# A 512-token layer stack: the recurrence's triangular inverse on packed 32x32 blocks, with some work and some loads moved

## The chip, the cores and the metric

The kernel runs on one core of a Trainium2 chip. Its time is the device time of one execution in microseconds. TensorE (PE) multiplies matrices, with its weight loads shown as PEld; VectorE (DVE), ScalarE (ACT) and GpSimd (POOL) work element by element; SyncE (SP) issues most of the transfers.

## The reference

One sequence of 512 tokens with 1024 features goes through three layers in float32. The first layer has a latent attention (8 heads) and an RWKV-7 recurrence (8 heads of 64) side by side, an output projection, and a mixture of 32 experts, of which each token takes two of one group. The other two layers have differential attention, retention, a short convolution, gates and a feed-forward block. The part around the change is the recurrence. For each head, with a state S of 64x64, each token computes

```
sa    = S @ (-kk_t)
S     = S * d_t + outer(sa, b_t) + outer(v_t, k_t)
y_t   = S @ r_t
```

## The kernel before

Features or tokens lie on the 128 partitions. The recurrence works in blocks of 64 tokens (NCH = 8 blocks) and on two heads at a time (c = 0 to 3, one head on each half of the partitions). For each c there is a preparation, `rwkv_prepare`, without the state, and then a scan over the 8 blocks, `rwkv_scan`, which carries the state ST. All four engines run the same list of parts, `rwkv_order`, each in its own function (`rwkv_pe`, `rwkv_act`, `rwkv_dve`), and wait for each other by semaphores. The preparation of c + 1 is woven with the scan of c: `STEPS_BEHIND` names the parts behind which one step or state of the scan stands. So the first preparation runs without a scan, and the last scan without a preparation; between the last scan's steps stand pieces of the output projection ("early", L1038).

Inside a block the tokens depend on each other, which takes the inverse of a unit triangular 64x64 matrix for each head and block, 16 for each c. The parts:

- "first" and "second" (L946) make products of decayed keys and queries for 16 blocks, "masks" and "others" cut them to triangles on DVE. `PRODUCTS` has five of them, each in two banks.
- The inverse starts with the 2x2 blocks of the diagonal and doubles them at the levels 2, 4, 8, 16, 32. Each level has a "cross" (one job, `block_products`, L1063, of 16 products of 64x64, then DVE multiplies the result with the level's mask into XX) and a "grow" (two jobs iy and iz, whose results DVE adds to the inverse TI and its transpose TT; one job at the last level).
- "hats", "bonus", "turned" and "keyed" make the other factors; KV is the keyed values. "read" (L984) multiplies TI with TKA into RD, which ACT copies.
- A scan's "step" (L999 to L1014) starts the state's and the output's sums, multiplies TI with KV (L1007) and adds RD times the state (L1011); DVE copies that to US. "state" (L1022, L1027) multiplies US into the next state and the output. "mean", "spread" and "output" normalize and gate the result into H.

The 8 PSUM banks are given out in turn to the jobs in the order of `job_names`; a job waits until its bank's job before has been taken. POOL adds the early projections to X (L1956). Behind the last scan come the last slice of the projection (L836), the router, a scatter of the tokens to sorted rows (L1964), and the experts in pairs: gate and up (L1803), turning the next pair's rows (L901), combining the pair before (L1783, L1784), and down (L1831). Their weights come through `fill_gates` (L2946, three buffers) and `fill_down` (L2952, two) on SP's queue, each behind a wait for its buffer; the sorted rows come back on the same queue (L3005, L3016). Helpers record every DVE and ACT operation under their own line: L534 is tensor_tensor, L540 scalar_tensor_tensor, L544 and L548 activations.

Of the kernel before, what the change touches and what calls it, by code (L numbers as in the profile page):

```python
# [22 lines left out]
P = 128  # L23
# [42 lines left out]
MASKS = ["upper", "upper_eq", "lower", "lev1", "lev1T", "lev2", "lev4", "lev8", "lev16", "lev32", "eye"]  # L66
EARLY_COLS = [("perm96", 128)] + [(name, 64) for name in MASKS] + [
    ("causal", 512), ("scan_keep", 512), ("inv_freq", 1), ("iota32", 32), ("iota4", 4), ("spare_row", 8), ("row_index", NPAIR), ("row_names", P), ("filling", 124)]
# [79 lines left out]
PRODUCTS = {"abT": ("AT", "BT"), "ab": ("BT", "AT"), "ak": ("KT", "AT"), "br": ("BT", "RT"), "kr": ("KT", "RT")}  # L148

# [101 lines left out]
def rwkv_jobs(part, c, n):  # L251
# [3 lines left out]
    if part == "latent":  # L255
        return [f"wp{c}"] if n[0] == 0 else []
    blocks = [f"m{x}{c}_{hh}" for x in PRODUCTS for hh in range(2)]
# [4 lines left out]
            "read": [f"rta{c}_{pp}" for pp in range(2)],  # L262
            "step": [f"cu{c}_{n}", f"cy{c}_{n}"] + ([f"cs{c}_{n}"] if n < NCH - 1 else []), "state": [],
# [84 lines left out]
def build(nc, ts_, out):  # L348
# [45 lines left out]
    with ExitStack() as ctx:  # L394
# [205 lines left out]
        names += [f"{n}{q}" for q in range(2) for n in ("RT", "TKV", "TKB", "TKK", "TI", "MB", "MR", "KV", "RD", "BON", "G")]  # L600
# [305 lines left out]
        def rwkv_pe(pe, part, c, n):  # L906
# [29 lines left out]
            elif part in ("first", "second"):  # L936
                pe.e.wait_ge(*pe.nth("factors" if part == "first" else "late_factors", c + 1))
                for x, (l_, r_) in list(PRODUCTS.items())[0:2] if part == "first" else list(PRODUCTS.items())[2:]:
                    left, right = W[l_], W[f"RT{q}"] if r_ == "RT" else W[r_]
                    pss = [bank_of(f"m{x}{c}_{hh}") for hh in range(2)]  # L940
                    for hh in range(2):
                        pe.e.wait_ge(*pe.emptied(f"m{x}{c}_{hh}"))
                    for i_ in range(NT):
                        for pp in range(2):
                            for hh in range(2):
                                i = mm(pss[hh][halves_[pp], 64 * i_:64 * i_ + 64], left[halves_[hh], tk(2 * i_ + pp)],  # L946
                                       right[halves_[hh], tk(2 * i_ + pp)], start=True, stop=True)
                                if i_ == NT - 1 and pp == 1:
                                    i.then_inc(pe.fills(f"m{x}{c}_{hh}"), 1)
# [2314 lines left out]
```

## Time and profile before

| | us |
|---|---|
| median of 3 runs | 2321.38 (2315.29 to 2324.45) |
| the profiled execution | 2318.21 |
| its span in the trace | 2316.4 |
| its mean granted clock | 0.991 |

The span is what the profiler saw from the first to the last instruction; the execution's own time has 1.8 us more around it. Times in the trace count from the span's start. Busy times of PE are modelled at their ends, so a busy PE need not be PE at its peak. A row of PE counts records, of which a float32 matmul has two. "Idle before" names what released the engine.

### The profile page before, as it was taken

Reading aid. Unit: us, or ns where it says so; the run is one execution under the profiler, and the core shown is the slowest. Engines: PE = TensorE matmul, PEld = TensorE weight load, DVE = VectorE, ACT = ScalarE, POOL = GpSimd, SP = SyncE. Lnnn points to the kernel's source line nnn. Section 1 sums busy time; section 2 is a strip of 40 time slices with the busy share of each in tenths; the row PEclk is TensorE's granted clock in tenths of the full one; section 3 lists DMA queues with packets and bytes.
Section 4 is the critical chain, followed back from the end, with each engine's and each line's share of the span. In section 5 each row is a group of like instructions: output and inputs, shape, how many; then the busy total and the mean of one; then the engine's idle time right before and its main releaser. Section 6 shows DMA issues by size and latency. Waiting matters only on the chain.

```text
span 2316.4 us, 31205 instructions
## 1 busy us (share of the span) xinstructions
PE 2247.0 (97%) x12630; PEld 1662.3 (72%) x12630; DVE 1324.1 (57%) x2207; ACT 758.8 (33%) x1200; POOL 716.3 (31%) x331
## 2 busy tenths in 40 slices
PE   8989889989999999999999999999999999999999
PEld 3555566744444886688888888888767887888887
DVE  6775666456565478743567674114875345766700
ACT  3555222231111445422333332233443234333311
POOL 4320000110000341244444444444223444444443
PEclk9999999999999999999999999999999999999999
DMA  4253000289998431133333332223222333333322
GB/s 180 73 132 89 27 3 2 75 341 409 420 420 358 151 91 55 55 100 95 97 92 100 99 93 75 98 99 114 64 64 75 99 100 92 95 97 100 91 97 85
DMA packets 78863, 289.70 MB, mean 125 GB/s; under 512 B 7232, under 2 KB 8640, under 8 KB 78208
## 3 DMA queue, kind: packets, MB, share of 16 engines
q1 hardware_dynamic: 75808, 281.43, 36.0%
q0 software_dynamic: 1152, 4.19, 0.5%
q8 instruction: 102, 1.67, 0.3%
q10 hardware_dynamic: 1760, 2.06, 0.3%
q14 instruction: 41, 0.34, 0.0%
HBM read 277.90 MB, written 18.15 MB: 128 GB/s over the span
## 4 chain that ended last, share of the span: by engine, by line
PE 87%; DVE 7%; issue 2%; ACT 1%; DMA 1%; SPq 1%; POOL 0%; DVEq 0%; another core or an unknown queue 0%; ACTq 0%
PE bank L2256 13%; PE bank L2257 13%; PE bank L2258 13%; PE bank L1803 4%; PE bank L2415 3%; PE bank L2417 3%; PE bank L2416 3%; DVE arena L534 3%; PE bank L1063 2%; PE bank L2241 2%; PE bank L2243 2%; PE bank L2242 2%; PE bank L1831 2%; DVE arena L540 2%; PE bank L693 1%
## 5 line engine op out<-in xcount | busy, mean ns | idle before, releaser
L1976 POOL TENSOR_TENSOR ring_low<-ring,W_high 128x1024 fp32r<-128x1024 f32 x252 | 607.6, 2411 | 1079.6 <-ACT W_high L544 1079.6
L544 ACT ACTIVATE W_high<-ring 128x1024 fp32r<-128x1024 f32 x264 | 279.8, 1060 | 846.1 <-PE bank L2258 543.4
L2256 PE MATMUL bank<-H_high,W_high 128*128 128x512 f32 x1408 | 555.0, 394 | 0.4 <-DVE arena L540 0.4
L2257 PE MATMUL bank<-H_low,W_high 128*128 128x512 f32 x1408 | 548.9, 390 | 0.0
L2258 PE MATMUL bank<-H_high,ring_low 128*128 128x512 f32 x1408 | 548.8, 390 | 0.0
L2256 PEld LDWEIGHTS bank<-H_high,W_high 128*128 128x128 f32 x1408 | 264.6, 188 | 70.0 <-issue 14.8
L2258 PEld LDWEIGHTS bank<-H_high,ring_low 128*128 128x128 f32 x1408 | 264.7, 188 | 55.6
L2257 PEld LDWEIGHTS bank<-H_low,W_high 128*128 128x128 f32 x1408 | 264.7, 188 | 55.0 <-issue 1.4
L534 DVE TENSOR_TENSOR arena<-bank,root 128x512 f32<-128x512 f32 x116 | 79.7, 688 | 199.0 <-PE bank L2258 198.7
L540 DVE SCALAR_TENSOR_TENSOR arena<-arena 128x512 f32<-128x512 f32 (+2 forms) x64 | 118.0, 1844 | 99.0 <-ACT arena L548 98.6
L544 ACT ACTIVATE arena<-bank 128x512 f32<-128x512 f32 (+5 forms) x189 | 81.4, 449 | 262.6 <-PE bank L1027 73.6
L534 DVE TENSOR_TENSOR arena<-arena 128x512 f32<-128x512 f32 (+5 forms) x181 | 158.5, 878 | 8.0 <-DMA arena<-in_p 3.9
L540 DVE SCALAR_TENSOR_TENSOR X<-bank,X 128x512 f32<-128x512 f32 x32 | 22.1, 692 | 214.9 <-PE bank L2417 201.2
L2415 PE MATMUL bank<-arena_split,W_high 128*128 128x512 f32 x352 | 137.0, 389 | 0.1
L2417 PE MATMUL bank<-arena_split,ring_low 128*128 128x512 f32 x352 | 136.9, 389 | 0.0
L2416 PE MATMUL bank<-arena_split,W_high 128*128 128x512 f32 x352 | 136.9, 389 | 0.0
L540 DVE SCALAR_TENSOR_TENSOR arena<-arena,bank 64x64 f32<-64x64 f32 (+2 forms) x112 | 52.8, 474 | 136.5 <-ACT arena L548 78.9
L540 DVE SCALAR_TENSOR_TENSOR arena<-arena,p 128x512 f32<-128x512 f32 x104 | 106.3, 1022 | 40.8 <-ACT arena L548 39.0
L548 ACT ACTIVATE arena<-arena 128x512 f32<-128x512 f32 (+3 forms) x182 | 110.0, 618 | 50.2 <-DVE arena L534 15.4
L2241 PE MATMUL bank<-arena_split,W_high 128*128 128x512 f32 x256 | 99.8, 390 | 2.8 <-DVE arena_split L534 2.8
L2243 PE MATMUL bank<-arena_split,ring_low 128*128 128x512 f32 x256 | 99.6, 389 | 0.0
L2242 PE MATMUL bank<-arena_split,W_high 128*128 128x512 f32 x256 | 99.6, 389 | 0.0
(305 smaller groups left out, 3357.2 us busy)
## 6 DMA issues: line engine op xcount, KB each, us to landing
ring<-in_stream SPq DMA_DIRECT2D x287, 512.0 KB, 3.6
arena<-in_stream SPq DMA_DIRECT2D x22, 2048.0 KB, 20.9
arena<-in_stream SPq DMA_DIRECT2D x18, 1024.0 KB, 17.5
ring<-in_stream SPq DMA_DIRECT2D x5, 2048.0 KB, 19.5
H<-in_stream SPq DMA_DIRECT2D x5, 2048.0 KB, 23.0
sorted_x<-in_zero_row SPq DMA_DIRECT2D x4, 2048.0 KB, 13.9
arena<-sorted_x SPq DMA_DIRECT2D x15, 512.0 KB, 19.4
cst<-in_stream SPq DMA_DIRECT2D x7, 1024.0 KB, 18.5
```

Source lines behind the costliest of these rows:

```text
L534: return V.tensor_tensor(o, a, b, op)
L540: return V.scalar_tensor_tensor(out=o, in0=a, scalar=s, in1=b, op0=op0, op1=op1)
L544: return S.activation(o, i, f)
L1976: return G.tensor_tensor(ring_low[:, slot, :], ring[:, slot, :], W_high[:, s % 2, :].bitcast(F32), ALU.subtract)
L2241: mm(bank_of(job)[:, :], wh[:, k, :], high, start=k == ks[0], stop=False)
L2242: mm(bank_of(job)[:, :], wh[:, k, :], low, start=False, stop=False)
L2256: mm(ps[:, :], wh[:, k, :], H_high[:, k, :], start=k == 0, stop=False)
L2257: mm(ps[:, :], wh[:, k, :], H_low[:, k, :], start=False, stop=False)
L2258: i = mm(ps[:, :], wl[:, k, :], H_high[:, k, :], start=False, stop=k == KD - 1)
L2415: mm(ps[:, :], wh[:, t_ % TPS, :], high, start=k == 0, stop=False)
L2416: mm(ps[:, :], wh[:, t_ % TPS, :], low, start=False, stop=False)
L2417: i = mm(ps[:, :], wl[:, t_ % TPS, :], high, start=False, stop=k == KF - 1)
```

## The change

The inverse works on the 32x32 blocks of the diagonal alone, packed: four of them stand on the four quarters of the partitions, so that the tiles are 128x256 in place of 128x512 and each of `block_products` runs 32 products of 32x32 (four tiles of the array at once). "first" makes the diagonal blocks of both triangles and the off-diagonal ones by themselves (bank f holds two halves, bank g one), and ACT copies the lower ones (MT, MTX). At level 32 the two halves of each 64x64 are joined: cross uses MTX, grow writes both sides, and ACT and DVE put the pieces into TI. The product of TI with the keyed values, which each step did, is done once in "read" for all blocks (riv); a step's DVE copy becomes an addition, and step 0 has no product of its own. The products "ak" and "br" share a bank.

Besides: the arena's tiles are put in another order, and the early projections go to four slices of the weights w1; POOL's additions of m = 4 to 7 wait for the last "output"; the weights of pair 0 and the small table `before` are loaded in parts from the end of the third scan on (`cy2_7`, `rta3_1`, `cy3_7`), not after the last; and in the experts' loop the sorted rows are asked for ahead of the gates. The later layers' semaphores "Ly" and "Lhid" become one, "Lhalves", with the same counts. The masks' table has the same length as before.

```diff
+SHARED = {"abT": ("f", 0), "ab": ("g", 0), "ak": ("s", 0), "br": ("s", 256), "kr": ("t", 0)}
...
-    blocks = [f"m{x}{c}_{hh}" for x in PRODUCTS for hh in range(2)]
+    blocks = [f"b{x}{c}_{hh}" for x in "fgst" for hh in range(2)]
...
-            "read": [f"rta{c}_{pp}" for pp in range(2)],
-            "step": [f"cu{c}_{n}", f"cy{c}_{n}"] + ([f"cs{c}_{n}"] if n < NCH - 1 else []), "state": [],
+            "read": [f"rta{c}_{pp}" for pp in range(2)] + [f"riv{c}"],
+            "step": ([f"cu{c}_{n}"] if n else []) + [f"cy{c}_{n}"] + ([f"cs{c}_{n}"] if n < NCH - 1 else []), "state": [],
...
-        names += [f"{n}{q}" for q in range(2) for n in ("RT", "TKV", "TKB", "TKK", "TI", "MB", "MR", "KV", "RD", "BON", "G")]
+        scanned, kept = ["RT", "TKV", "TKB", "TKK", "TI", "MB", "MR", "KV", "RD"], ["BON", "G"]
+        names += [f"{n}1" for n in kept + scanned] + [f"{n}0" for n in scanned + kept]
...
-        W.update(YB=W["GS"], MT=W["LW"], TT=W["A"], TKA=W["KK"], KH=W["KK"], KT=W["KP"], BT=W["B"], XX=W["SQ"], MK=W["RS"],
+        W.update(YB=W["GS"], MT=W["LW"][:, 0:256], MTX=W["LW"][:, 256:512], TT=W["A"][:, 0:256], TP=W["A"][:, 256:512], TKA=W["KK"], KH=W["KK"], KT=W["KP"], BT=W["B"], XX=W["SQ"][:, 0:256], MK=W["RS"],
...
-        EARLY_OUT = [W["ENL"], W["EL"], W["ELX"], W["KP"]]
+        EARLY_OUT = [w1[:, TPS * P + 512 * i:TPS * P + 512 * i + 512] for i in range(4)]
...
+        quarters = [slice(32 * n, 32 * n + 32) for n in range(4)]
+
+        def packed(hh, i_):
+
+            return slice(128 * hh + 32 * i_, 128 * hh + 32 * i_ + 32)
...
-                for x, (l_, r_) in list(PRODUCTS.items())[0:2] if part == "first" else list(PRODUCTS.items())[2:]:
+                if part == "first":
+                    for hh in range(2):
+                        pe.e.wait_ge(*pe.emptied(f"bg{c}_{hh}"))
+                        pe.e.wait_ge(*pe.emptied(f"bf{c}_{hh}"))
+                    for b, left, right, other, at_ in (("g", W["BT"], W["AT"], 0, 0), ("f", W["AT"], W["BT"], 0, 0), ("f", W["AT"], W["BT"], 1, 128)):
+                        for i_ in range(NT):
+                            for n_, rows in enumerate(quarters):
+                                for hh in range(2):
+                                    of = [64 * (2 * i_ + n_ // 2) + 32 * ((n_ + x) % 2) for x in (0, other)]
+                                    i = mm(bank_of(f"b{b}{c}_{hh}")[rows, at_ + 32 * i_:at_ + 32 * i_ + 32], left[halves_[hh], of[0]:of[0] + 32],
+                                           right[halves_[hh], of[1]:of[1] + 32], start=True, stop=True)
+                                    if i_ == NT - 1 and n_ == 3 and (b, other) != ("f", 0):
+                                        i.then_inc(pe.fills(f"b{b}{c}_{hh}"), 1)
+                for x, (l_, r_) in () if part == "first" else list(PRODUCTS.items())[2:]:
...
                 pe.e.wait_ge(*pe.emptied(f"ix{c}_{n}"))
+                if n == 2:
+                    pe.e.wait_ge(*pe.nth("lower_in", 2 * c + 2))
                 pe.e.wait_ge(*pe.nth("tinv", c + 1)) if n == 2 else pe.e.wait_ge(*pe.taken(f"iy{c}_{n // 2}"))
-                i = block_products(bank_of(f"ix{c}_{n}"), W["MT"], W[f"TI{q}"])
+                ps = bank_of(f"ix{c}_{n}")
+                if n < 32:
+                    i = block_products(ps, W["MT"], W["TP"])
+                else:
+                    for hh, i_, pp in itertools.product(range(2), range(NT), range(2)):
+                        low, at_ = quarters[2 * pp + 1], packed(hh, i_)
+                        i = mm(ps[quarters[2 * pp], at_], W["MTX"][low, at_], W["TP"][low, at_], start=True, stop=True)
...
-                i = block_products(bank_of(f"iy{c}_{n}"), W["TT"], W["XX"])
+                ps = bank_of(f"iy{c}_{n}")
+                if n < 32:
+                    i = block_products(ps, W["TT"], W["XX"])
+                else:
+                    for hh, i_, n_ in itertools.product(range(2), range(NT), range(4)):
+                        rows, at_ = quarters[n_], packed(hh, i_)
+                        i = mm(ps[rows, at_], W["TT"][rows, at_], cc("eye", rows) if n_ % 2 else W["XX"][rows, at_], start=True, stop=True)
...
+                pe.e.wait_ge(*pe.nth("left_in", c + 1))
...
+                pe.e.wait_ge(*pe.emptied(f"riv{c}"))
+                pe.e.wait_ge(*pe.taken(f"rwk{c}"))
+                for hh in range(2):
+                    for i_ in range(NT):
+                        for tp in halves_:
+                            i = mm(bank_of(f"riv{c}")[tp, fe(hh, i_)], W[f"TI{q}"][tp, blk(hh, i_)], W[f"KV{q}"][tp, fe(hh, i_)], start=True, stop=True)
+                i.then_inc(pe.fills(f"riv{c}"), 1)
...
-                pe.e.wait_ge(*pe.emptied(f"cu{c}_{n}"))
-                for hh in range(2):
-                    i = mm(ps[tp, halves_[hh]], W[f"TI{q}"][tp, blk(hh, i_)], W[f"KV{q}"][tp, fe(hh, i_)],
-                           start=n == 0 or hh == 0, stop=True, skip_group_check=True)
                 if n:
+                    pe.e.wait_ge(*pe.emptied(f"cu{c}_{n}"))
                     pe.e.wait_ge(*pe.taken(f"cs{c}_{n - 1}"))
-                    i = mm(ps[tp, 0:P], W[f"RD{q}"][:, tk(n)], W["ST"], start=False, stop=True, skip_group_check=True)
-                i.then_inc(pe.fills(f"cu{c}_{n}"), 1)
-                if n:
+                    mm(bank_of(f"cu{c}_{n}")[tp, 0:P], W[f"RD{q}"][:, tk(n)], W["ST"], start=True, stop=True).then_inc(pe.fills(f"cu{c}_{n}"), 1)
...
-                pe.e.wait_ge(*pe.taken(f"cu{c}_{n}"))
+                pe.e.wait_ge(*pe.taken(f"cu{c}_{n}" if n else f"riv{c}"))
+                us = W["US"] if n else W[f"KV{q}"]
...
-            for hh in range(2):
-                for i_ in range(NT):
-                    for tp in halves_:
-                        i = mm(ps[tp, blk(hh, i_)], left[tp, blk(hh, i_)], right[tp, blk(hh, i_)], start=True, stop=True)
+            for hh, i_ in itertools.product(range(2), range(NT)):
+                for rows in quarters:
+                    at_ = packed(hh, i_)
+                    i = mm(ps[rows, at_], left[rows, at_], right[rows, at_], start=True, stop=True)
...
+            elif part == "masks":
+                for hh in range(2):
+                    sc.e.wait_ge(*sc.filled(f"bf{c}_{hh}"))
+                    both = W["LW"].rearrange("p (x h w) -> p x h w", x=2, h=2)
+                    act_(both[:, :, hh, :], bank_of(f"bf{c}_{hh}")[:, 0:256].rearrange("p (x w) -> p x w", x=2), ACT.Copy).then_inc(sc.tells("lower_in"), 1)
...
+            elif part == "grow" and n == 16:
+                sc.e.wait_ge(*sc.taken(f"iy{c}_16"))
+                act_(sides(W[f"TI{q}"])[:, :, 0, :], c32(W["TP"]), ACT.Identity, scale=cc("upper_side")).then_inc(sc.tells("left_in"), 1)
...
+                sc.e.wait_ge(*sc.filled(f"riv{c}"))
+                act_(W[f"KV{q}"], bank_of(f"riv{c}")[:, :], ACT.Copy).then_inc(sc.takes(f"riv{c}"), 1)
...
+                def levelled(b, o, mask, hh):
+
+                    return tt(c32(o[:, 128 * hh:128 * hh + 128]), c32(bank_of(f"b{b}{c}_{hh}")[:, 0:128]), over32(mask, NT), ALU.mult)
...
+                        dv.e.wait_ge(*dv.filled(f"bg{c}_{hh}"))
+                        levelled("g", w["TP"], "lev1", hh).then_inc(dv.takes(f"bg{c}_{hh}"), 1)
...
+                        dv.e.wait_ge(*dv.taken(f"bg{c}_{hh}"))
+                    tt(c32(w["TP"]), c32(w["TP"]), over32("eye", NCH), ALU.add).then_inc(dv.tells("tinv"), 1)
...
-                    tt(c64(w[f"TI{q}"]), c64(w[f"TI{q}"]), over("eye", NCH), ALU.add).then_inc(dv.tells("tinv"), 1)
+                        dv.e.wait_ge(*dv.nth("lower_in", 2 * c + hh + 1))
+                        levelled("f", w["TT"], "lev1T", hh).then_inc(dv.takes(f"bf{c}_{hh}"), 1)
...
-                tt(c64(w["XX"]), c64(bank_of(f"ix{c}_{n}")[:, :]), over(f"lev{n}", NCH), ALU.mult).then_inc(dv.takes(f"ix{c}_{n}"), 1)
+                ps = bank_of(f"ix{c}_{n}")
+                if n < 32:
+                    tt(c32(w["XX"]), c32(ps[:, 0:256]), over32(f"lev{n}", NCH), ALU.mult).then_inc(dv.takes(f"ix{c}_{n}"), 1)
+                else:
+                    for rows in quarters[0::2]:
+                        i = V.tensor_copy(w["XX"][rows, :], ps[rows, 0:256])
+                    i.then_inc(dv.takes(f"ix{c}_{n}"), 1)
...
-                tt(w[f"TI{q}"], w[f"TI{q}"], bank_of(f"iy{c}_{n}")[:, :], ALU.add).then_inc(dv.takes(f"iy{c}_{n}"), 1)
+                if n < 32:
+                    tt(w["TP"], w["TP"], bank_of(f"iy{c}_{n}")[:, 0:256], ALU.add).then_inc(dv.takes(f"iy{c}_{n}"), 1)
+                else:
+                    V.tensor_copy(sides(w[f"TI{q}"])[:, :, 1, :], c32(bank_of(f"iy{c}_{n}")[:, 0:256])).then_inc(dv.takes(f"iy{c}_{n}"), 1)
...
-                    tt(w["TT"], w["TT"], bank_of(f"iz{c}_{n}")[:, :], ALU.add).then_inc(dv.takes(f"iz{c}_{n}"), 1)
+                    tt(w["TT"], w["TT"], bank_of(f"iz{c}_{n}")[:, 0:256], ALU.add).then_inc(dv.takes(f"iz{c}_{n}"), 1)
+            elif part == "step" and n:
+                tp, i_ = halves_[n % 2], n // 2
+                dv.e.wait_ge(*dv.taken(f"riv{c}"))
                 dv.e.wait_ge(*dv.filled(f"cu{c}_{n}"))
-                V.tensor_copy(w["US"][tp, :], bank_of(f"cu{c}_{n}")[tp, 0:P]).then_inc(dv.takes(f"cu{c}_{n}"), 1)
+                tt(w["US"][tp, :], w[f"KV{q}"][tp, i_ * P:i_ * P + P], bank_of(f"cu{c}_{n}")[tp, 0:P], ALU.add).then_inc(dv.takes(f"cu{c}_{n}"), 1)
...
+                if m == 4:
+                    po.e.wait_ge(*po.nth("rw_out", 4))
...
+            sp.e.wait_ge(*sp.filled(f"cy2_{NCH - 1}"))
+            fill_gates(0, (1,))
+            e.dma_start(BEFORE, ts_["before"]).then_inc(ev("before_in"), 16)
             sp.e.wait_ge(*sp.filled("iy3_32"))
             sp.e.wait_ge(*sp.taken("rb3"))
             fill_gates(2)
-            sp.e.wait_ge(*sp.nth("rw_out", 4))
-            e.dma_start(BEFORE, ts_["before"]).then_inc(ev("before_in"), 16)
-            fill_gates(0)
-            sp.e.wait_ge(*sp.nth("early_added", 8))
+            sp.e.wait_ge(*sp.filled("rta3_1"))
             fill_down(0)
+            sp.e.wait_ge(*sp.filled(f"cy3_{NCH - 1}"))
+            fill_gates(0, (0,))
             sp.e.wait_ge(*sp.filled("wo5"))
...
                 sp.e.wait_ge(*sp.filled(f"gu{p}"))
                 if p < NPAIR - 3:
-                    fill_gates(p + 3)
                     sp.e.wait_ge(*sp.filled(f"xt1_{p}"))
                     e.dma_start(XG[1 - j], sorted_x[(p + 3) * P:(p + 4) * P, :]).then_inc(ev(f"rows_in{1 - j}"), 16)
+                    fill_gates(p + 3)
```

## Rows read from the trace of the kernel before

**Rows 1.** Page, part 4: share of the last chain by engine.
```profile
PE 87%; DVE 7%; issue 2%; ACT 1%; DMA 1%; SPq 1%; POOL 0%; DVEq 0%; another core or an unknown queue 0%; ACTq 0%
```

**Rows 2.** Stretches: length; PE, PEld, DVE, ACT, POOL busy; granted clock; DMA share, GB/s.
```profile
253.20:269.50 16.30, 11.96 (x362) 11.10 (x359) 8.09 (x12) 0.60 (x1) 0.00 (x0) 1.00 0.01 3
...
318.90:335.30 16.40, 13.75 (x140) 6.86 (x140) 11.25 (x21) 10.05 (x17) 0.00 (x0) 1.00 0.01 1
335.30:342.10 6.80, 5.88 (x140) 4.92 (x140) 6.53 (x15) 0.22 (x1) 0.00 (x0) 0.50 0.01 4
342.10:369.50 27.40, 25.40 (x613) 22.31 (x613) 17.23 (x39) 4.16 (x11) 0.00 (x0) 1.00 0.01 3
...
428.90:462.10 33.20, 32.12 (x245) 22.19 (x245) 10.77 (x26) 7.84 (x19) 7.89 (x7) 1.00 0.20 81
...
505.40:755.30 249.90, 245.52 (x1183) 117.52 (x1183) 147.38 (x254) 35.39 (x69) 4.72 (x2) 1.00 0.98 396
```

**Rows 3.** The chain in order of time, third preparation: start us, us, what.
```profile
357.76 1.84 PE bank L1063 x58
...
362.09 1.95 PE bank L1063 x61
...
374.60 0.55 ACT arena L544 x2
```

**Rows 4.** PE in order of time, first preparation: start us, us, form [idle before].
```profile
263.32 3.24 PE L1063 MATMUL bank<-arena 64*64 64x64 f32 x96 [0.83 <-issue]
267.39 1.15 PE L1063 MATMUL bank<-arena 64*64 64x64 f32 x32 [0.83 <-issue]
```

**Rows 5.** PE in order of time: products, a job of the inverse, transposes.
```profile
236.73 0.29 PE L946 MATMUL bank<-arena 64*64 64x64 f32 x4
...
236.73 2.10 PE L946 MATMUL bank<-arena 64*64 64x64 f32 x128
...
337.77 3.93 PE L946 MATMUL bank<-arena 64*64 64x64 f32 x128
...
343.71 1.14 PE L1063 MATMUL bank<-arena 64*64 64x64 f32 x32
...
351.09 1.97 PE L1055 MATMUL bank<-matrices,arena 128*128 128x128 f32 x16
```

**Rows 6.** PE in order of time around a change of tile size.
```profile
360.79 0.22 PE L1003 MATMUL bank<-arena 64*64 64x64 f32 x1
...
360.97 0.39 PE L1007 MATMUL bank<-arena 64*64 64x64 f32 x4
361.30 0.43 PE L1011 MATMUL bank<-arena 128*64 128x128 f32 x2
...
362.02 0.27 PE L1063 MATMUL bank<-arena 64*64 64x64 f32 x2
```

**Rows 7.** DVE and ACT in order of time, third preparation.
```profile
340.17 1.42 DVE L534 TENSOR_TENSOR arena<-bank,early 128x256 f32<-128x256 f32 x4
...
347.49 1.27 DVE L534 TENSOR_TENSOR arena<-arena,bank 128x512 f32<-128x512 f32 x2
...
351.78 2.06 ACT L544 ACTIVATE arena<-bank 128x512 f32<-128x512 f32 x4 [0.25 <-PE bank L1055]
```

**Rows 8.** POOL, DVE and PE in order of time at the last scan's end.
```profile
458.26 1.28 POOL L1956 TENSOR_TENSOR X<-X,arena 128x512 f32<-128x512 f32 x1 [3.89 <-ACT arena L544]
...
460.13 1.79 DVE L534 TENSOR_TENSOR H<-arena 128x512 f32<-128x512 f32 x1
...
460.83 1.03 PE L1038 MATMUL bank<-H,early 128*128 128x256 f32 x4
```

**Rows 9.** SP's issues in order of time, and a stretch of the router.
```profile
462.33 0.99 SPq L2946 DMA_DIRECT2D arena<-in_stream  x2
...
509.58 0.81 SPq L3005 DMA_DIRECT2D arena<-sorted_x  x2
...
486.00:490.00 4.00, 2.63 (x13) 2.66 (x14) 2.73 (x16) 0.20 (x1) 0.00 (x0) 0.50 0.22 91
```

More of the change, by code:

```diff
@@ L990, in rwkv_pe @@
                 tp = halves_[pp]
-                ps, py = bank_of(f"cu{c}_{n}"), bank_of(f"cy{c}_{n}")
+                py = bank_of(f"cy{c}_{n}")
                 if n == 0:
-                    pe.e.wait_ge(*pe.taken(f"rwk{c}"))
+                    pe.e.wait_ge(*pe.taken(f"rt{c}_k"))
                     pe.e.wait_ge(*pe.taken(f"rta{c}_0"))
@@ L1224, in mla_turned, with c32, sides @@
             act_(o, ps[:, 0:(i_ + 1) * P].rearrange("p (n w) -> p n w", n=i_ + 1), ACT.Copy).then_inc(sc.takes(f"mt{h}_{i_}"), 1)
+        def c32(a):
+            return a.rearrange("p (n w) -> p n w", w=32)
+        def sides(a):
+            return a.rearrange("p (n x w) -> p n x w", x=2, w=32)
         def rwkv_act(sc, part, c, n):
@@ L1532, in masked @@
                 def masked(x, o, mask, hh):
-                    return tt(c64(w[o][:, 256 * hh:256 * hh + 256]), c64(bank_of(f"m{x}{c}_{hh}")[:, 0:256]), over(mask, NT), ALU.mult)
+                    b, at_ = SHARED[x]
+                    return tt(c64(w[o][:, 256 * hh:256 * hh + 256]), c64(bank_of(f"b{b}{c}_{hh}")[:, at_:at_ + 256]), over(mask, NT), ALU.mult)
+                def levelled(b, o, mask, hh):
+                    return tt(c32(o[:, 128 * hh:128 * hh + 128]), c32(bank_of(f"b{b}{c}_{hh}")[:, 0:128]), over32(mask, NT), ALU.mult)
@@ L1547, in rwkv_dve @@
                     for hh in range(2):
-                        masked("abT", "TT", "lev1T", hh).then_inc(dv.takes(f"mabT{c}_{hh}"), 1)
-                    for hh in range(2):
-                        dv.e.wait_ge(*dv.taken(f"mabT{c}_{hh}"))
-                    tt(c64(w["TT"]), c64(w["TT"]), over("eye", NCH), ALU.add).then_inc(dv.chained(), 1)
+                        dv.e.wait_ge(*dv.taken(f"bf{c}_{hh}"))
+                    tt(c32(w["TT"]), c32(w["TT"]), over32("eye", NCH), ALU.add).then_inc(dv.chained(), 1)
@@ L1552, in rwkv_dve @@
                 for x, o, mask in (("ak", "MK", "upper"), ("br", f"MB{q}", "upper_eq"), ("kr", f"MR{q}", "upper_eq")) if part == "others" else ():
                     for hh in range(2):
-                        dv.e.wait_ge(*dv.filled(f"m{x}{c}_{hh}"))
-                        masked(x, o, mask, hh).then_inc(dv.takes(f"m{x}{c}_{hh}"), 1)
+                        b = SHARED[x][0]
+                        dv.e.wait_ge(*dv.filled(f"b{b}{c}_{hh}"))
+                        if x == "br":
+                            dv.e.wait_ge(dv.chain, dv.n)
@@ L1556, in rwkv_dve @@
+                        masked(x, o, mask, hh).then_inc(dv.chained() if x == "ak" else dv.takes(f"b{b}{c}_{hh}"), 1)
             elif part == "cross":
@@ L2394, in pe_L @@
                     pe.e.wait_ge(*pe.emptied(f"wout{m}"))
-                    i = product(f"wout{m}", wh, wl, range(KD), Y_PARTS, ready="Ly" if m == 0 else None)
+                    i = product(f"wout{m}", wh, wl, range(KD), Y_PARTS, ready="Lhalves" if m == 0 else None)
                     i.then_inc(pe.fills(f"wout{m}"), 1)
@@ L3106, in shape_constants @@
     c = {"ident": a == b, "ones": np.ones((P, P)), "blk64": same64,
-         "upper": same64 & (a < b), "upper_eq": same64 & (a <= b), "lower": same64 & (b < a)}
-    for lev in (1, 2, 4, 8, 16, 32):
+         "upper": same64 & (a < b), "upper_eq": same64 & (a <= b)}
+    for lev in (1, 2, 4, 8, 16):
         m = ((a // (2 * lev)) == (b // (2 * lev))) & (a % (2 * lev) < lev) & (b % (2 * lev) >= lev)
@@ L3112, in shape_constants @@
     c["eye"] = a == b
+    for name in BLOCK_MASKS:
+        c[name] = np.concatenate([c[name][32 * n:32 * n + 32, 32 * n:32 * n + 32] for n in range(4)], 0)
+    c["upper_side"] = a % 64 < 32
     for name in MASKS:
```

49 lines of the change are left out of this document (21 added, 28 removed).

## The prediction

> **What bounds the kernel now.** I read the page's chain first [rows 1]: seven eighths of what ended last is TensorE (PE), so most of the span can only shrink where PE's own work shrinks or where PE waits. The change sits between 236 and 505 us, so next came the busy times by stretch [rows 2]. In them the reader is to see three kinds of stage. In the first preparation (253.2 to 269.5) no scan runs beside it, and PE is busy for 11.96 of 16.30 us: a chain between PE and VectorE (DVE). In the later preparations (342.1 to 369.5 is one of three) a scan is woven in, and PE is busy for 25.40 of 27.40 us: PE's own work. The last scan (428.9 to 462.1) is full on PE too (32.12 of 33.20). The experts' stage behind them is full on PE (245.52 of 249.90) and on DMA (0.98) at once. The chain of waits [rows 3] and the records in order of time [rows 4 to 6] then give what one job of the inverse costs.
>
> **A job of the inverse, before and after.** A matrix product is two PE records. A job (L1063) is 16 products of 64x64, 32 records on two tiles of the array. Records on one tile follow each other after (0.39-0.22)/3 = 57 ns when 64 weight columns are loaded [rows 6], and after (1.97-0.27)/15 = 113 ns with 128 columns [rows 5]; so the time of a round goes with the columns, and I take 30 ns for 32 columns. Four tiles do overlap: four records start within 0.29-0.27 = 0.02 us, 7 ns apart [rows 5]. Before, a job has 16 rounds of 58 ns, 0.93 us (the row of 32 records has 1.14, with the last one's own 0.22 [rows 5, 6]). After, it has 32 products, 64 records on four tiles, 16 rounds of 30 ns: 0.5 us. The bounds: 64 x 7 ns = 0.45 if only the issue counts, and 0.93 again if a round doesn't shrink with the columns.
> The Trainium skill (TensorE: Matmul & The Clock Gate, Back-to-back issue gap) puts a floor of about 25 ns under the distance of two matmuls with up to 64 columns; by it a job would cost 64 x 25 = 1.6 us and the change would lose, but the records here start 7 ns apart on different tiles, so the trace doesn't agree for tiled work.
> New is that the tile size changes between neighbours. A scan's matmuls are 64x64 and larger, so the level's jobs now differ from them on both sides. The trace has such a step from 64x64 to 128x64: L1007's last of four records starts at 361.14 (360.97+0.39-0.22), L1011's first at 361.30 [rows 6], 0.16 instead of 0.06, and the first record after a change takes 0.27 where others take 0.22 [rows 6]; I take 0.15 a change, with 0 as the other end.
>
> **First preparation.** One level takes 267.39-263.32 = 4.07 us [rows 4]: cross 0.93, its tail and DVE's mask 0.22+0.83, two jobs 1.86, the rest a wait for DVE's add. DVE's operations go from 128x512 to 128x256, from 0.64 (two in 1.27) to 0.355 us (four in 1.42) [rows 7], so the wait of 0.83 falls to 0.5. After: 0.5 + 0.22 + 0.5 + 0.5 + 0.72 = 2.45 us, for the next cross waits 0.72 for the add, longer than the second job lasts. Three levels give 3 x 1.6 = 4.8 us. The last level (half of the products, copies for masks) gives about 1.1. At the head, the products use eight banks, not ten, so the last ones no longer wait for masks; the first part has 192 records for 64 (8 tiles, 7 ns each: 1.3 us). The cross starts about 1.5 us earlier and level 2 is shorter, but DVE's six masks of "others" and the hats still stand before the transposes: 2.2 us. Against it, read gets riv: 32 records on two tiles, 0.93 us, and an ACT copy of 128x512 (2.06/4 = 0.5 to 0.6 [rows 7]) ahead of the table load: 0.9 us. Sum 7.2.
>
> **Later preparations.** 4.33 us lie between the grow jobs of two levels (357.76 and 362.09 [rows 3]), all PE: three jobs, 2.8, and 1.54 for a step and a state. After: three jobs 1.5; 1.54 less the two products TI x KV of the step (L1007, 0.23); three changes of tile size 0.45: 3.26. Three levels save 3.2. DVE needs about 2 us a level and hides. The head runs at 1.2 GHz, the lower of the two clock levels (granted 0.50 from 335.3 to 342.1 [rows 2], where 128 records took 3.93 us instead of 2.10 [rows 5]): 192 records at 14 ns and the 96 others at 29 end at about 343.0, the cross starts 0.7 earlier than at 343.71, and with its three shorter jobs and masks 2.2 are left at the transposes. The last cross gives 0.3. Sum 5.7 each. From there the way to the next table load is ACT's and DVE's (mean, spread, root) and keeps its length, but the copy of riv stands behind the two copies of read (374.60 [rows 3]) and ahead of that load: 0.6 later, in the second and third preparation. So 5.1 + 5.1 + 5.7 = 15.9. Step 0 needs no cu; its state waits for riv's copy, covered by the decay part (first scans) or by early products (last).
>
> **Last scan.** PE is full, so seven steps without TI x KV give 7 x 0.23 = 1.6. GpSimd's (POOL's) additions of m = 4 to 7 go behind the last output. Today two of them lie on DVE's last products: 1.79 us for H where 0.69 is usual [rows 8]. That would be 2 us, but PE's own early products end at 461.86 (460.83+1.03 [rows 8]) and would then be last: 0.2. Queued behind POOL's wait are only those four additions (4 x 1.27 = 5.1 us) and much later the scatter; DVE needs the first of them only after four more products of the output projection with their routing.
>
> **Transfers.** The halves of gates(0), down(0) and the small table go ahead of where SP issues them today (462.33 [rows 9]) into an empty DMA; SP's new waits (cy2, rta3_1, cy3) have only these loads behind them. Nothing waits for them today, and the DMA runs nearly empty (0.22 at 486 to 490) before the experts' rows are asked for at 509.58 [rows 9]: no gain by itself, 0. In the experts' loop the rows go ahead of the gates, which start about 1 us later behind a full queue: 0. The bytes ahead of the last down weights stay the same. Masks, semaphore names and the arena's new order cost nothing: same bytes, same counts.
>
> **Sum.** 7.2 + 15.9 + 1.8 = 24.9 us. The profiled execution took 2318.21 (span 2316.4), so 2293.3; the median of the three runs is 3.2 higher, and I put 2295. Half a per cent, 11.6 us, is about what a measurement of this kernel can tell from no change. My forecast has 0.64. The likeliest case by its own bounds: without the cost of tile changes (9 levels x 0.45 = 4) 2291, and where the issue alone counts 2287; with DVE or ACT between jobs (0.3 more per job in 40 jobs) 2307.
>
> **Rivals.**
> *The clock falls oftener* (0.17). Shorter jobs leave PE emptier, above all in the first preparation, and the lower level comes today after thin stretches (318.9 to 335.3, PE 13.75 of 16.40, just ahead of 335.3 [rows 2]). Against it: the first preparation has PE at 11.96 of 16.30 and a granted 1.00. One more such stretch of 6.8 us in each preparation costs up to half of it, 3.4 us: 13.6, time 2307.
> *A round doesn't shrink* (0.08). Then only DVE's half masks, the banks and the lean step are left: about 3 in the first preparation and 1.8 in the last scan, against 1.2 more in each later one: 2317, no change. Against it stand the 57 and 113 ns.
> *The experts' loads hold the end* (0.05). With 0.98 DMA share in that stage [rows 2] an earlier start could turn into waiting: 2318. Against it, the stage's transfers are asked for by PE and by the scatter and start earlier with them.
> *Slower: the four tiles of a job don't overlap* (0.06). They write one bank at the same time, which the trace shows for two tiles only; the four tiles of 7 ns belong to two banks. One after the other a job costs 64 x 30 = 1.9 us: 1.4 more than I count in 52 jobs and 4.5 more in four heads, 91 us, time 2385. It turns at 14 ns a record (25 us over some 4,100 records).
> The cases give faster 0.81, same 0.13, slower 0.06. The range 2282 to 2309 takes in the clock rival and the lower bounds, and leaves out the other three.
>
> **What would show it.** Right: L1063 x64 in about 0.7 us with tail; 2.5 us between grows in the first preparation and 3.3 in the later ones; the last scan's end at about 437 instead of 462.1; the stage from the first gate matmul as long as before. Wrong: spacings of 14 ns or more, granted clock under 1.00 inside the levels, new waits of PE for ACT (lower_in, riv) or for banks, or an experts' stage that grows by what the scan gives.

## The result, and the profile after

The changed kernel takes 2356.32 us (median, 2354.57 to 2357.81), the kernel before 2320.32 in the same comparison: 1.0155 times as long, 95% interval 1.0135 to 1.0175. It is 36 us slower, where the forecast was 25 us faster. By stages, from PE's records in order of time (a preparation ends with the last record of "read"):

| stage | before | forecast | after |
|---|---|---|---|
| ahead of them | 236.7 | 236.7 | 237.1 |
| four preparations, from the first "first" product on | 33.4, 53.0, 50.6, 52.7 = 189.8 | 26.2, 47.9, 45.5, 47.0 = 166.7 | 45.6, 59.5, 63.8, 63.0 = 232.0 |
| last scan, to the last projection slice | 35.5 | 33.7 | 32.7 |
| that slice and the router, to the first gate matmul | 43.4 | 43.4 | 43.3 |
| experts, to the last down matmul | 248.4 | 248.4 | 246.7 |
| behind the experts | 1562.6 | 1562.6 | 1562.7 |

All of the loss lies in the preparations, and each of the four has a part of it. The stretches of the changed kernel (length; PE, PEld, DVE, ACT, POOL busy with their records; granted clock; DMA share, GB/s): all four preparations, the levels of the first one, the last scan, the experts.

```profile
237.09:469.06 231.97, 183.50 (x5602) 130.23 (x5601) 103.82 (x246) 53.98 (x110) 0.00 (x0) 0.75 0.05 15
263.50:276.50 13.00, 7.08 (x415) 6.46 (x414) 2.83 (x7) 0.51 (x1) 0.00 (x0) 0.50 0.02 4
469.10:501.80 32.70, 31.59 (x229) 21.56 (x230) 9.89 (x27) 8.29 (x19) 6.80 (x6) 1.00 0.62 242
545.10:791.70 246.60, 244.96 (x1182) 116.85 (x1182) 146.05 (x253) 34.12 (x67) 4.73 (x2) 1.00 0.98 398
```

The same four preparations before, in one row:

```profile
236.73:426.57 189.84, 167.25 (x3394) 127.31 (x3393) 121.74 (x252) 46.58 (x93) 0.00 (x0) 0.95 0.02 6
```

Two things are to be seen. PE's idle time rose from 189.84-167.25 = 22.6 to 231.97-183.50 = 48.5 us, by 25.9, and PE's busy time by 16.3, though each job's work shrank. DVE, on the other hand, has 18 us less to do. And the mean granted clock fell from 0.95 to 0.75: at two levels, 1.0 and 0.5, that is 2 x 0.05 x 190 = 19 us at 1.2 GHz before and 2 x 0.25 x 232 = 116 us after. The last scan (1.00) and the experts (1.00) are as they were.

Where PE idles shows in its records in order of time (start, us, form, idle before), here the levels of the first preparation, to be held against [rows 4]:

```profile
260.28 1.61 PE L1105 MATMUL bank<-arena 32*32 32x32 f32 x129 [0.57 <-issue]
263.84 1.07 PE L1105 MATMUL bank<-arena 32*32 32x32 f32 x63 [1.95 <-issue]
265.50 1.08 PE L1105 MATMUL bank<-arena 32*32 32x32 f32 x65 [0.58 <-issue]
267.47 1.93 PE L1105 MATMUL bank<-arena 32*32 32x32 f32 x127 [0.88 <-issue]
270.98 1.93 PE L1105 MATMUL bank<-arena 32*32 32x32 f32 x128 [1.58 <-issue]
275.11 1.06 PE L995 MATMUL bank<-arena 32*32 32x32 f32 x32 [2.20 <-issue]
```

The idle times all stand "<-issue": PE waited for nothing that the profile shows. Two kinds are mixed in them. The two of 0.6 us stand ahead of a grow, which waits for DVE's mask. The 1.95 and the 0.88 stand where no semaphore does, behind the first record of a cross and the 65th of a grow (a job has 64 records, a grow two jobs), and from 263.84 on 63+65 = 128, then 127, then 128 records lie between one long wait and the next. The last two, 1.58 and 2.20, lie at a border between jobs and can hold a wait for DVE as well. The DMA of the same 16 us (40 slices of 0.4 us; packets; queues):

```profile
DMA  0001000000002000000001000000002000000000
GB/s 0 0 0 41 0 0 0 0 0 0 0 0 41 0 0 0 0 0 0 0 0 41 0 0 0 0 0 0 0 0 41 0 0 0 0 0 0 0 0 0
DMA packets 4, 0.07 MB, mean 4 GB/s; under 512 B 0, under 2 KB 0, under 8 KB 0
...
q8 instruction: 4, 0.07, 1.9%
```

Four packets of 16 KB on the instruction queue, and nothing else moves. They lie in the slices from 261.2, 264.8, 268.4 and 272.0, 3.6 us apart, and PE goes on 2.6 to 3.1 us after each, at 263.84, 267.47, 270.98 and 275.11. 128 records with their 128 weight loads are 256 instructions; 16 KB make that 64 bytes each. So PE's own code comes in pieces of 128 records, and PE is done with what it has before the next one is there. Through all four preparations this queue brought 43 pieces for 5,601 records, and 26 for 3,393 before: 130 records a piece in both. Counted in the timeline, 20 stalls of over 0.1 us stand between two records of one and the same job, 25.1 us together; before, none does.

Where the code is there, the records run as fast as forecast. Later in the changed kernel, two jobs at the full clock, and what follows:

```profile
319.51 0.59 PE L678 MATMUL bank<-H,ring 128*128 128x512 f32 x1
320.03 1.31 PE L1105 MATMUL bank<-arena 32*32 32x32 f32 x128
321.28 0.33 PE L1064 MATMUL bank<-arena 64*64 64x64 f32 x4
```

128 records in (1.31-0.19)/127 = 8.8 ns each, 0.56 us a job.

### The profile page after: what moved, and what is told of

Its sections match the earlier page's. It is cut to its first block, busy times and chain, and to the rows that moved or that the text cites. A ratio compares the mean times of both kernels' runs of the same rounds, so it can differ in the third digit from the quotient of the medians.

```text
span 2354.4 us, 35638 instructions
## 1 busy us (share of the span) xinstructions
PE 2260.9 (96%) x14806; PEld 1662.5 (71%) x14806; DVE 1303.6 (55%) x2199; ACT 766.0 (33%) x1216; POOL 717.1 (30%) x331
## 3 DMA queue, kind: packets, MB, share of 16 engines
q8 instruction: 119, 1.95, 0.3%
## 4 chain that ended last, share of the span: by engine, by line
PE 89%; DVE 6%; issue 3%; DMA 1%; ACT 1%; SPq 0%; POOL 0%; DVEq 0%; another core or an unknown queue 0%; ACTq 0%
PE bank L2331 13%; PE bank L2332 13%; PE bank L2333 13%; PE bank L1876 4%; PE bank L2490 3%; PE bank L2491 3%; PE bank L2492 3%; DVE arena L536 2%; PE bank L1904 2%; PE bank L2316 2%; PE bank L2317 2%; PE bank L2318 2%; PE bank L1105 2%; PE bank L702 1%; DVE arena L542 1%
## 5 line engine op out<-in xcount | busy, mean ns | idle before, releaser
L2332 PEld LDWEIGHTS bank<-H_low,W_high 128*128 128x128 f32 x1408 | 264.8, 188 | 55.1 <-issue 1.4
L546 ACT ACTIVATE arena<-bank 128x512 f32<-128x512 f32 (+6 forms) x193 | 82.0, 442 | 256.4 <-PE bank L1069 67.3
L2492 PE MATMUL bank<-arena_split,ring_low 128*128 128x512 f32 x352 | 136.9, 389 | 0.0
L2031 POOL TENSOR_TENSOR X<-X,early 128x512 f32<-128x512 f32 x8 | 10.0, 1268 | 322.9 <-ACT early L546 322.9
```

The source lines that it names most:

```text
L546: return S.activation(o, i, f)
L2332: mm(ps[:, :], wh[:, k, :], H_low[:, k, :], start=False, stop=False)
L2492: i = mm(ps[:, :], wl[:, t_ % TPS, :], high, start=False, stop=k == KF - 1)
```

## The experiments

The expectations name three theories. A: PE's code arrives too slowly for so many short records. B: PE, with less to do, spends more time at the lower clock. C: the packed records are slow in themselves.

**Undo the packed inverse alone** (e1_wide_inverse), in `block_products`:
```diff
-                for rows in quarters:
-                    at_ = packed(hh, i_)
-                    i = mm(ps[rows, at_], left[rows, at_], right[rows, at_], start=True, stop=True)
+                for tp in halves_:
+                    i = mm(ps[tp, blk(hh, i_)], left[tp, blk(hh, i_)], right[tp, blk(hh, i_)], start=True, stop=True)
```
with the wide masks and the ten banks of products; riv, lean steps, loads and waits stay as the change has them.

> The changed kernel with the inverse on 64x64 blocks again (16 products a job, wide masks, ten banks of products), all else kept: keyed values in one go, lean steps, the loads, the waiting additions. Theory A (code supply: PE's instructions arrive in pieces of 16 KB, 128 records with their weight loads, one piece under way at a time, one per 3.5 to 4.1 us, so 27 to 32 ns a record over any long run of short records; the packed inverse has twice the records): the stalls of about 2 us between records of one line go, the three later preparations take about what they took before plus 1 us each for the keyed values, time 2312 to 2322. Theory B (the lower clock of an emptier PE alone costs it): the same time, so this run doesn't tell A from B; it tells both from a third, that the moved work (keyed values, loads, additions) carries the loss: then 2335 or more.

2316.92 us, 0.9984 of before (0.9964 to 1.0005). The preparations:

```profile
238.08:430.73 192.65, 168.11 (x3426) 128.10 (x3425) 121.95 (x250) 48.78 (x98) 0.00 (x0) 0.93 0.04 14
```

192.65 us, idle 24.5, clock 0.93, no stall inside a job. The packed inverse carries the whole loss, and the rest of the change is worth nothing that can be measured: 2.8 us more in the preparations (the keyed values), 2.8 less in the last scan.

**The disputed cost by itself** (e3_three_blocks). In the kernel before, ahead of the last grow job (two shapes shown of three):
```diff
+                    for i_ in range(128):
+                        at_ = slice(32 * (i_ % 16), 32 * (i_ % 16) + 32)
+                        for s_ in quarters:
+                            mm(ps[s_, at_], W["TT"][s_, at_], W["XX"][s_, at_], start=True, stop=True)
...
+                    for i_ in range(256):
+                        at_ = slice(64 * (i_ % 8), 64 * (i_ % 8) + 64)
+                        for tp in halves_:
+                            mm(ps[tp, at_], W["TT"][tp, at_], W["XX"][tp, at_], start=True, stop=True)
```

> The kernel before with three blocks of 1,024 records each added ahead of the last grow job of the fourth preparation, their results overwritten: 512 products of 32x32 on four tiles with 32 columns, the same with 128 columns, 512 products of 64x64 on two tiles with 64 columns. Theory A: all three take the same, 27 to 32 ns a record, 28 to 33 us each; the first shows a stall every 128 records, the third none or nearly none. Theories B and C: the first takes 7 to 9 ns a record at the full clock (7 to 9 us), 14 at the lower one (14 us), without stalls; the second and third 28 to 31 us each.

2406.06 us in one run. The groups of PE's records in that stretch (busy, mean ns of one | idle before, releaser):

```profile
L980 PE MATMUL bank<-arena 32*32 32x128 f32 x1024 | 30.5, 274 | 0.7 <-issue 0.6
L984 PE MATMUL bank<-arena 64*64 64x64 f32 x1024 | 30.1, 218 | 0.0
L976 PE MATMUL bank<-arena 32*32 32x32 f32 x1024 | 13.9, 223 | 13.3 <-issue 13.3
```

The first block in order of time:

```profile
427.47 1.27 PE L976 MATMUL bank<-arena 32*32 32x32 f32 x128 [2.08 <-issue]
430.93 1.93 PE L976 MATMUL bank<-arena 32*32 32x32 f32 x128 [2.18 <-issue]
434.38 1.93 PE L976 MATMUL bank<-arena 32*32 32x32 f32 x128 [1.53 <-issue]
438.11 1.93 PE L976 MATMUL bank<-arena 32*32 32x32 f32 x128 [1.80 <-issue]
442.11 1.93 PE L976 MATMUL bank<-arena 32*32 32x32 f32 x128 [2.08 <-issue]
445.84 1.93 PE L976 MATMUL bank<-arena 32*32 32x32 f32 x128 [1.80 <-issue]
449.57 1.07 PE L976 MATMUL bank<-arena 32*32 32x32 f32 x63 [1.80 <-issue]
```

The instruction queue beside it, one packet for each group:

```profile
q8 instruction: 7, 0.11, 1.6%
```

No semaphore stands in this block. PE works 128 records and waits 1.5 to 2.2 us, again and again: from 430.93 to 449.57 five groups, 3.73 us each, 29.1 ns a record. The whole block took 26.8 us (its first 189 records came without a wait), the one of four times the columns 31.1 and the one on 64x64 tiles 30.1 (their starts lie at 423.61, 450.45 and 481.59, the end at 511.7). Three shapes come out at 26 to 30 ns a record. Only the first tells the theories apart: the other two would stand near 28 ns by the array's own spacing as well (113/4 and 57/2 ns [rows 5, 6]), and they show next to no stall. The lower clock doesn't make this: 128 records last 1.27 us at the full clock and 1.93 at the lower one, and the groups come every 3.5 to 4.0 us either way. Theories B and C fall for this block.

**Half the records** (e2_one_pass). In `block_products`:
```diff
-                    i = mm(ps[rows, at_], left[rows, at_], right[rows, at_], start=True, stop=True)
+                    i = mm(ps[rows, at_], upper(left)[rows, at_], upper(right)[rows, at_], start=True, stop=True)
```
where `upper` takes the upper half of each float32 as bf16.

> The changed kernel with the jobs of the inverse at levels 2 to 16 made from the upper halves of their operands (bf16), so that a product is one record, not two; this changes the inverse's precision. Per preparation 384 of some 1,100 short records go. Theory A (code supply): the records per level fall to the number of before, most of the 2 us stalls go, and most of the 42 us that the preparations lost come back: 2295 to 2320. Theory B (clock): PE is emptier still, the lower clock holds for as long or longer: 2345 to 2360. Theory C (the packed records are slow in themselves, 9 ns for 7 and a change of tile size): 48 jobs less 32 records of 9 ns, 14 us: about 2342.

2317.37 us, 0.9980 (0.9962 to 0.9998): 39 us less than the changed kernel. Its levels in the first preparation, in order of time:

```profile
258.70 0.66 PE L1109 MATMUL bank<-arena 32*32 32x32 bf16 x64 [0.64 <-issue]
259.82 0.37 PE L1109 MATMUL bank<-arena 32*32 32x32 bf16 x32 [0.45 <-DVE arena L536]
261.04 0.37 PE L1109 MATMUL bank<-arena 32*32 32x32 bf16 x33 [0.85 <-DVE arena L536]
262.28 0.67 PE L1109 MATMUL bank<-arena 32*32 32x32 bf16 x63 [0.87 <-issue]
263.61 0.69 PE L1109 MATMUL bank<-arena 32*32 32x32 bf16 x64 [0.66 <-DVE arena L536]
```

From the grow of level 4 (258.70) to that of level 16 (263.61) it is 4.91 us, 2.46 a level where the forecast has 2.45, with one stall of the supply in it (0.87, behind the 33rd record). So a level of the forecast length exists, at half the forecast's records; that the two lengths agree is partly chance, as the jobs here are shorter than the forecast's and the stall isn't in it. Yet the time is at the upper end of A's range. All four preparations:

```profile
238.92:432.68 193.76, 159.07 (x4066) 105.41 (x4065) 102.36 (x246) 53.75 (x110) 0.00 (x0) 0.76 0.06 19
```

Clock 0.76: PE, emptier, spends 2 x 0.24 x 194 = 93 us at 1.2 GHz, which is B beside A.

**Work added** (e4_filled, e5_one_pass_filled). Ahead of each job of the changed kernel:
```diff
+            for _ in range(2):
+                mm(ps[:, 256:512], cc("ones"), right, start=True, stop=True)
```
and one of these instead of two ahead of each job of the one-pass kernel.

> The changed kernel with work added: ahead of each job of the inverse at levels 2 to 16 two products of 128x128 with 256 columns into the unused half of the job's bank, four records of about 0.23 us, 0.9 us a job, 48 jobs, 43 us of PE work in all. If PE's own time is what counts (theory C): 2395 to 2400. Theory A: the code of the next pieces arrives while the added work runs, four more records a job cost 0.1 us: 2355 to 2370, with the stalls between records shorter by what is added. If the lower clock costs much of the 36 us (theory B on top of A): the fuller PE holds the full clock for more of the preparations, and the time falls although work is added: 2325 to 2350.

> The kernel of e2_one_pass (packed jobs in one pass from bf16 halves) with one product of 128x128 with 256 columns added ahead of each job of levels 2 to 16, two records, some 0.45 us, 48 jobs, 22 us of PE work. In e2_one_pass the stalls inside jobs are down to 13 us, but the preparations spend 92 us at the lower clock and PE is idle for 35 us of them. Theory B (the lower clock has its own price, some 16 us in the changed kernel): the fuller PE keeps the full clock, the preparations get shorter than e2_one_pass's 193.8 us although work is added: 178 to 190, time 2302 to 2314. If the clock costs nothing: the added work fills idle time in the first preparation and lengthens the others: 200 to 212, time 2323 to 2335.

The four preparations of the first:

```profile
237.82:473.74 235.92, 210.78 (x5794) 148.42 (x5793) 103.36 (x246) 53.48 (x110) 0.00 (x0) 0.91 0.04 12
```

and of the second:

```profile
234.55:428.87 194.32, 169.89 (x4162) 110.10 (x4161) 103.22 (x246) 53.44 (x110) 0.00 (x0) 0.89 0.04 13
```

The added records in the first, in the second, and the product of the bonus in the first (busy, mean ns; its line in the changed kernel stands below, under "Later preparations"):

```profile
L1103 PE MATMUL bank<-arena,matrices 128*128 128x256 f32 x192 | 58.6, 432 | 4.2 <-DVE arena L536 2.5 <-issue 1.7
L1106 PE MATMUL bank<-arena,matrices 128*128 128x256 f32 x96 | 36.0, 460 | 4.6 <-DVE arena L536 2.7 <-issue 1.9
L933 PE MATMUL bank<-arena,matrices 128*128 128x512 f32 x8 | 4.4, 626 | 0.0
```

The first took 2358.26 us (1.0157, 1.0121 to 1.0193), which is in A's range, the second 2316.72 (0.9978, 0.9963 to 0.9992), between the two ranges given for it. By a record's (1.03-0.40)/3 = 0.21 us [rows 8] the additions would be 192 x 0.21 = 40 and 96 x 0.21 = 20 us of work; in place, where they change the tile size and some run at 1.2 GHz, they took more: 55.3 and 32.6 us of PE's time, counted from each record's start to the next one's or to its own end. Yet they cost 2 us and nothing. In the first, idle fell by 23.4, from 48.5 to 25.1 (the code arrives while the added work runs), the records of the jobs took 6.0 us less, and all other matmuls, the same instructions in both kernels, 22.0 less (141.8 to 119.8). In the second idle fell by 10.3, the jobs' records by 1.6 and all others by 20.2 (142.8 to 122.6). These 22 and 20 us the full clock gave back: time at 1.2 GHz fell by 116-42 = 74 and 93-43 = 50 us. So a microsecond at the lower clock costs 0.3 to 0.4 us of PE's time here, and the 97 us that the changed kernel has more of it than the kernel before some 30 us, an estimate. B's numbers were missed in both (no shorter time came of it), and A alone doesn't explain the matmuls outside the jobs; the two together do.

**Fewer records in full precision, and both** (e8_turned_by_dve, e9_turned_one_pass). Instead of the second grow job VectorE turns the blocks:
```diff
-                    tt(w["TT"], w["TT"], bank_of(f"iz{c}_{n}")[:, 0:256], ALU.add).then_inc(dv.takes(f"iz{c}_{n}"), 1)
+                    V.transpose(w["TT"], w["TP"]).then_inc(dv.tells("tinv"), 1)
```

> The changed kernel in full precision, without the second grow job of levels 2 to 16: VectorE turns the 32x32 blocks of the new TP into TT instead of adding a second job's result to it. 64 of 192 records of a level go, 1,024 of some 5,600 in the preparations. Theory A (code supply): the stalls inside jobs (25.1 us in the changed kernel with 5,599 records, 13.1 in e2_one_pass with 4,065) fall with the records, to some 17 us at 4,575, and the preparations come between those two as well, 200 to 212 us for 232.0 and 193.8: time 2323 to 2336. Theory B alone (the clock): the emptier PE keeps the lower clock, only the 16 jobs of 0.6 us go: preparations 220 to 225, time 2343 to 2348.

> The kernel of e8_turned_by_dve with the jobs of levels 2 to 16 in one pass from bf16 halves, as in e2_one_pass (this changes the inverse's precision): 3,550 records in the preparations, about as many as the kernel before has in them (3,393). Theory A: few stalls inside jobs, under 10 us, and the forecast's gain for the first preparation shows at last: preparations 180 to 190 us, time 2303 to 2314. If the lower clock takes back what the records give (theory B on top): preparations 190 to 196, time 2313 to 2320, with 90 us or more at the lower clock.

2326.29 us (1.0025, 1.0009 to 1.0041) and 2310.18 (0.9956, 0.9939 to 0.9974), stalls inside jobs 14.0 and 9.5 us. The preparations of the first:

```profile
237.62:439.76 202.14, 164.62 (x4578) 113.73 (x4577) 103.84 (x246) 53.58 (x110) 0.00 (x0) 0.80 0.05 15
```

and of the second:

```profile
239.65:425.11 185.46, 151.15 (x3554) 98.84 (x3553) 103.46 (x246) 53.31 (x110) 0.00 (x0) 0.78 0.05 17
```

Both fall as A has it, and both keep 80 us at the lower clock. But the first preparation of the second is 31.4 us, 2.0 less than before: the 7.2 of the forecast, expected to show here, does not. Packed kernels in a row, records and length of the four preparations: 3,553 and 185.5; 4,065 and 193.8; 4,577 and 202.1; 5,601 and 232.0. They differ in more than the count, in the passes of a product and in who turns the blocks.

**One pass on wide blocks** (e6_wide_one_pass), the kernel of the first experiment with `upper` in its jobs.

> The kernel of e1_wide_inverse (64x64 jobs) with the jobs of the inverse in one pass from the upper halves of the operands (bf16; this changes the inverse's precision): 16 records a job where e1_wide_inverse has 32. Theory A alone: fewer records than any of the others, no stalls inside jobs; each job 0.47 us for 0.93, three jobs in four levels of three preparations, 1.4 us a level, and less where DVE leads: 15 to 20 us less than e1_wide_inverse, 2297 to 2302. Theory B beside it: PE is emptier than in e1_wide_inverse (half-clock 27 us in its preparations), the lower clock comes for 60 us or more and takes the gain back: 2305 to 2317.

2306.22 us, 0.9928 of before (0.9906 to 0.9949), the fastest of all, at the price of the bf16 operands. The preparations:

```profile
238.21:420.85 182.64, 147.31 (x2530) 98.01 (x2529) 120.92 (x250) 48.91 (x98) 0.00 (x0) 0.81 0.06 19
```

2,529 records, no stall inside a job, and 10 us less in the preparations than with full precision, where A alone had 15 to 20: the clock is 0.81, 69 us at 1.2 GHz for 27, and the matmuls outside the jobs took some 14 us more than in the first experiment's kernel (125.3 for 111.1, counted as above), as B beside A had it.

**Old loads** (e7_wide_old_loads), the first experiment's kernel with the loads and additions of before.

> The kernel of e1_wide_inverse with the loads of the expert weights where the kernel before has them, the sorted rows behind the gates again and no wait ahead of the additions of m = 4 to 7. If the moved loads are what makes the experts' stage 2.4 us and the router 0.7 us shorter in e1_wide_inverse: these stages go back to 248.4 and 43.35 us, time 2 to 3 us above e1_wide_inverse. If these differences come from run to run: no change in either.

2316.50 us (0.9975, 0.9965 to 0.9986), no different from 2316.92. The experts' stage is 246.0 us with the old loads and 245.9 with the moved ones, so the moved loads do not shorten it. The router took 44.5 us for 42.6; in the kernels with the moved loads it lies anywhere between 42.6 and 44.6, so this difference isn't shown to be theirs.

## Why the prediction was wrong, step by step

**A job.** This is the step that failed. "The bounds: 64 x 7 ns = 0.45 if only the issue counts, and 0.93 again if a round doesn't shrink with the columns" holds for one job: the round did shrink (4 x 8.8 = 35 ns, I took 30), and a job takes 0.56 us for 0.5. But a third bound was left out: 64 records also need half a piece of code, 64 x 29.1 = 1.9 us when job follows job. The kernel before stood right beside that price, at 57 ns a round of two records [rows 6], 28 ns a record. The 57 ns are the array's own, as the prediction read them: four records on one tile stand 57 ns apart in [rows 6], too far for code at 29 ns each to be what holds them, and the added block on 64x64 tiles, two records a round, ran without a stall. So two limits lay side by side, no row of before shows the second, and a shorter round ran into it.
The Trainium skill (Runtime: NRT & Kernel Launch, Instruction fetch mechanics) says that an engine's code is refilled in 16 KiB blocks of 256 instructions, and that crossing a block is mostly hidden, because instructions are dispatched more slowly than blocks arrive. The trace agrees on the block and not on the hiding: at 8.8 ns a record a block lasts 1.1 us, and one comes every 3.7.
The prediction set aside a price of 1.6 us a job because records on different tiles start 7 ns apart. They do stand close, 8.8 ns apart over two jobs; that the three jobs of a level took 5.35 us all the same, 1.8 each, is for the most part the code's doing.
That the late piece is what PE waits for rests on three counts: stalls that stand 128 records apart in the packed levels and in the first added block, one packet for each group, and stalls that shrink with the records. No run changed the size of an instruction, nor the time that a piece takes to come.

**Tile size changes.** 0.15 each held, with 0.13 here: the last of the two jobs' records starts at 320.03+1.31-0.19 = 321.15, the scan's first at 321.28.

**First preparation.** 7.2 less were forecast, 12.2 more came. "192 records ... 1.3 us" became 1.8, with a stall of 1.99 in the products behind them, and a level of 2.45 us took (270.98-260.28)/2 = 5.35 between grows, longer than the 4.07 before [rows 4], for 192 records are one and a half pieces, 192 x 29.1 = 5.6 us.

**Later preparations.** 15.9 less were forecast, 29.9 more came. Their jobs stand between steps, where pieces can catch up, so a part of the stalls is hidden; but the lower clock falls on the large matmuls beside them. The product of the bonus, all eight records of four preparations (busy, mean ns), in the changed kernel:

```profile
L933 PE MATMUL bank<-arena,matrices 128*128 128x512 f32 x8 | 8.5, 1141 | 0.8 <-issue 0.8
```

and before:

```profile
L924 PE MATMUL bank<-arena,matrices 128*128 128x512 f32 x8 | 4.4, 626 | 0.0
```

**Last scan.** 1.8 less were forecast, 2.8 came: 0.4 from the additions (33.07 us in the kernel with the old ones), for which I had 0.2, the rest from the seven lean steps. DVE's last product shows the additions gone, 0.69 us for 1.79 [rows 8], with POOL behind it:

```profile
499.30 0.69 DVE L536 TENSOR_TENSOR H<-arena 128x512 f32<-128x512 f32 x1
...
500.06 4.96 POOL L2031 TENSOR_TENSOR X<-X,early 128x512 f32<-128x512 f32 x4 [5.63 <-ACT early L546]
```

**Transfers.** Nothing was forecast, and nothing came: router 43.3 for 43.4. The experts' stage is 1.7 us shorter and stays so with the old loads; what shortens it is open. It is 246 to 247 us in every kernel here that has the arena's new order, and 248.1 in the one with three blocks, which has the old; nothing tried that apart.

**The rivals.** "The clock falls oftener" (0.17) was true, with some 30 us for the 13.6 that I gave it, but on top of the other loss and not in place of part of a gain. It was priced by stretches of 6.8 us, one in each preparation; there are about 97 us more. "Slower" (0.06) had the place where it turns, 14 ns a record, and the wrong mechanism: the four tiles do overlap. What I named as its signs, spacings of 14 ns or more and a clock under 1.00 inside the levels, is what the profile shows, the first as a mean over groups and not as a distance. The sum had a slip as well, on which nothing hangs: 2293.3 and 3.2 make 2296.5, not 2295.

## What to carry to other kernels

Where a stage is made of many small matmuls, count its records beside its array time: in long runs a record on four tiles with 32 columns cost 26 to 29 ns here, though it needs 8.8 ns when its code is there. Cutting a matmul into smaller ones that run at once gained nothing here, as the code doubled; taking records away did: one pass for two took 39 us off the changed kernel, a turn on VectorE 30. And a PE that is emptied spends more of its time at 1.2 GHz: in the wide one-pass kernel 42 us more of it cost the other matmuls some 14 us, while the preparations won 10.

## What the runs showed of the hardware

- PE's code comes in packets of 16,384 bytes, 256 instructions, about 3.7 us from one to the next when PE waits for them; a bf16 product, one record, needs half the code of a float32 product, two.
- Records on four tiles of 32x32 follow each other after 8.8 ns over two jobs, where the first four start 7 ns apart.
- 192 added records with 256 columns, 55 us of PE's time, cost 2 us, and 96 of them, 33 us, nothing: they ran while code was on its way, and the granted clock rose from 0.75 to 0.91 and from 0.76 to 0.89.
- A microsecond at 1.2 GHz in place of 2.4 cost 0.3 to 0.4 us of PE's time in these stages (22 us for 74, 20 for 50).
